# Block masks as bytes, block choice after a head's last mask tiles, first head's loads issued sooner

### What is the reference?

```python
k_mean = k_blocks.mean(axis=3)                      # 16 blocks of 256 keys, 8 heads of 128
s_blk = einsum('bhqd,bhnd->bhqn', qc, k_mean)
s_blk = where(blk_ids < blk, s_blk, -inf)
_, sel = top_k(s_blk, 3)
...
p = softmax(concatenate([s_sel, s_own]))            # s = q . k * dh**-0.5, causal in the own block
out = einsum(p_sel, v_sel) + einsum(p_own, v_own)
```

### What was edited?

The DRAM scratch for the block choice, its turned copy in SBUF and the masks become unsigned bytes instead of bf16; the tiles that they multiply stay bf16. The three steps of the next head's block choice come after the multiplies of units 36, 38 and 39 instead of 30, 33 and 36; the inversion of the first half's sums comes behind the last unit instead of unit 34. For the first head, the load of kT_scr, a bias load, and the first three masks are issued before the last store of values, and the load of v_scr after it.

```diff
--- before.py
+++ after.py
@@ -6,6 +6,7 @@
 
 F32 = mybir.dt.float32
 BF16 = mybir.dt.bfloat16
+U8 = mybir.dt.uint8
 AF = mybir.ActivationFunctionType
 ALU = mybir.AluOpType
 AX = mybir.AxisListType
@@ -142,7 +143,7 @@
     out_d = nc.dram_tensor("out", [8, 128, 2048], F32, kind="ExternalOutput").ap()
     kT_d = nc.dram_tensor("kT_scr", [8, 128, 4096], BF16).ap()
     v_d = nc.dram_tensor("v_scr", [8, 128, 32, 128], BF16).ap()
-    sel_d = nc.dram_tensor("sel_scr", [8, 128, 128], BF16).ap()
+    sel_d = nc.dram_tensor("sel_scr", [8, 128, 128], U8).ap()
     den_d = nc.dram_tensor("den_scr", [8, 2, 4, 512], F32).ap()
     rec_d = nc.dram_tensor("rec_scr", [8, 2, 512], F32).ap()
 
@@ -208,7 +209,7 @@
         memT = P(24, 4096).rearrange("p (k m) -> p k m", k=16)
         m_w = [1024 - 128 * g for g in range(8)]
         m_off = [2 * sum(m_w[:g]) for g in range(8)]
-        mask = P(0, 9216)
+        mask = P(0, 4608).bitcast(U8)
         bsb = P(24, 1024, F32)
         mvt = [otmp[:, 128 * i:128 * i + 128].bitcast(BF16) for i in range(2)]
         pT = [P(kb, 512) for kb in (*range(28, 40), *range(18, 22))]
@@ -218,7 +219,7 @@
         sm = P(48, 128, F32).rearrange("p (t n) -> p t n", t=8)
         sel = P(48.5, 128, F32).rearrange("p (t n) -> p t n", t=8)
         top8 = P(49, 64, F32).rearrange("p (t e) -> p t e", t=8)
-        selb, selT = P(49.25, 128), P(49.5, 128)
+        selb, selT = P(49.25, 128), P(49.5, 64).bitcast(U8)
         mtmp = P(50, 512, F32)
         dsb = [P(52 + 2 * i, 512, F32) for i in range(2)]
         qT = [P(56 + 2 * i, 1024) for i in range(2)]
@@ -389,6 +390,20 @@
 
         def sp_program(h):
             e = Engine(h)
+            def load_kt(hd):
+                h.dma_start(out=kt_sb[hd % 2], in_=kT_d[hd]).then_inc(l_kt[hd % 2].handle, l_kt[hd % 2].up(hd, by=16))
+
+            def load_vh(hd):
+                h.dma_start(out=vh_sb[hd % 2], in_=v_d[hd]).then_inc(l_vh[hd % 2].handle, l_vh[hd % 2].up(hd, by=16))
+
+            def load_mask(hd, g):
+                if hd >= 1:
+                    e.wait_ge(dve_msk, hd - 1, max(i for i, u in enumerate(UNITS) if any(k[0] == g for k, _, _ in u[2])))
+                e.wait_ge(st_sel, hd)
+                src = sel_d[hd].rearrange("(n t) q -> n (t q)", t=8)[2 * g:2 * g + 2, 128 * g:1024].partition_broadcast(128)
+                dst = mask[:, m_off[g]:m_off[g] + 2 * m_w[g]].rearrange("p (a w) -> p a w", a=2)
+                h.dma_start(out=dst, in_=src).then_inc(l_mask[g].handle, l_mask[g].up(hd, by=16))
+
             e.wait_ge(l_vg[1][7])
             h.dma_start(out=past_s[:], in_=past_d.rearrange("p (t n) -> p t n", t=8)).then_inc(l_past.handle, l_past.up(by=16))
             h.dma_start(out=addc[:], in_=addc_d.rearrange("p (t n) -> p t n", t=8)).then_inc(l_addc.handle, l_addc.up(by=16))
@@ -418,37 +433,22 @@
                     h.dma_start(out=v_d[4 * half:4 * half + 4, :, n0:n0 + 3, :].rearrange("h p n d -> p h n d"), in_=vst[g % 2][:, 4 * half:4 * half + 4]).then_inc(
                         s.handle, s.up(g, by=16))
                     if g == 7 and half == 0:
+                        for i in range(4):
+                            e.wait_ge(st_ko[i], 4 + i)
+                        e.wait_ge(st_k[0], 6)
+                        e.wait_ge(st_k[1], 7)
+                        e.wait_ge(pe_kv, "v", 7, 2, 0)
+                        load_kt(0)
+                        e.wait_ge(pe_proj, "mv", 7, 1)
+                        h.dma_start(out=bsb, in_=bs_d.partition_broadcast(128)).then_inc(l_bs.handle, l_bs.up(by=16))
                         store_sel(h, e, 0)
-
-            def load_kt(hd):
-                h.dma_start(out=kt_sb[hd % 2], in_=kT_d[hd]).then_inc(l_kt[hd % 2].handle, l_kt[hd % 2].up(hd, by=16))
-
-            def load_vh(hd):
-                h.dma_start(out=vh_sb[hd % 2], in_=v_d[hd]).then_inc(l_vh[hd % 2].handle, l_vh[hd % 2].up(hd, by=16))
-
-            def load_mask(hd, g):
-                if hd >= 1:
-                    e.wait_ge(dve_msk, hd - 1, max(i for i, u in enumerate(UNITS) if any(k[0] == g for k, _, _ in u[2])))
-                e.wait_ge(st_sel, hd)
-                src = sel_d[hd].rearrange("(n t) q -> n (t q)", t=8)[2 * g:2 * g + 2, 128 * g:1024].partition_broadcast(128)
-                dst = mask[:, m_off[g]:m_off[g] + 2 * m_w[g]].rearrange("p (a w) -> p a w", a=2)
-                h.dma_start(out=dst, in_=src).then_inc(l_mask[g].handle, l_mask[g].up(hd, by=16))
-
-            for i in range(4):
-                e.wait_ge(st_ko[i], 4 + i)
-            e.wait_ge(st_k[0], 6)
-            e.wait_ge(st_k[1], 7)
-            e.wait_ge(pe_proj, "mv", 7, 1)
-            h.dma_start(out=bsb, in_=bs_d.partition_broadcast(128)).then_inc(l_bs.handle, l_bs.up(by=16))
-            e.wait_ge(pe_kv, "v", 7, 2, 0)
-            load_kt(0)
-            for g in range(3):
-                load_mask(0, g)
-            e.wait_ge(pe_kv, "v", 7, 2, 1)
+                        for m in range(3):
+                            load_mask(0, m)
             for half in range(2):
                 e.wait_ge(st_vo[half])
                 for p in range(2):
                     e.wait_ge(st_v[p][half], 6 + p)
+            e.wait_ge(pe_kv, "v", 7, 2, 1)
             load_vh(0)
             for g in range(3, 8):
                 load_mask(0, g)
@@ -1226,15 +1226,14 @@
                         qc_in(0)
                     if ui == 10 and hd >= 1:
                         finish(hd - 1, 1)
-                    if ui == 34:
-                        invert_sums(hd, 0)
                     if nxt < 8:
-                        if ui == 30:
+                        if ui == 36:
                             past_scores(nxt)
-                        elif ui == 33:
+                        elif ui == 38:
                             three_best(nxt)
-                        elif ui == 36:
+                        elif ui == 39:
                             seen_blocks(nxt)
+                invert_sums(hd, 0)
                 take_sums(hd, 1)
                 if nxt < 8:
                     turned_sel(nxt)
```

### Where does the old version spend its time?

One profiled execution on the slowest core, in us unless ns is written; L12 is line 12 of the kernel. 1 busy time (PEld: TensorE's weight loads), 2 busy tenths in 40 slices (PEclk: granted clock), 3 DMA queues, 4 the chain that ended last, 5 costly groups with the idle time before them and its releaser, 6 DMA issues.

```text
span 1687.8 us, 24023 instructions; the slowest of 8 cores (1678.2 to 1687.8 us)
## 1 busy us (share of the span) xinstructions
PE 1653.2 (98%) x8696; PEld 803.2 (48%) x8696; DVE 630.6 (37%) x1202; ACT 401.3 (24%) x692; POOL 114.9 (7%) x221
## 2 busy tenths in 40 slices
PE   8999999999999899999999999999999999999997
PEld 4444555555555444444444444444444444444443
DVE  2882112111112245555455435421221311312587
ACT  2210100001001455666555422411011011011000
POOL 3100000000000000000000010011110111100000
PEclk9999999999999999999999999999999999999999
DMA  9997254444463765577667362447566474442831
GB/s 139 179 169 134 67 100 90 90 87 89 90 125 67 165 147 149 129 158 164 145 134 159 64 106 38 82 75 115 86 95 111 75 131 71 77 78 45 257 148 75
DMA packets 80722, 190.08 MB, mean 113 GB/s; under 512 B 12704, under 2 KB 42016, under 8 KB 74720
## 3 DMA queue, kind: packets, MB, share of 16 engines
q0 software_dynamic: 31248, 110.18, 40.5%
q1 hardware_dynamic: 49360, 78.36, 16.2%
HBM read 273.09 MB, written 25.59 MB: 177 GB/s over the span
## 4 chain that ended last, share of the span: by engine, by line
PE 91%; DMA 5%; DVE 1%; issue 1%; ACT 1%; POOL 0%; SPq 0%; DVEq 0%; ACTq 0%; POOLq 0%
PE ps L585 38%; PE ps L785 10%; PE ps L640 10%; PE ps L625 7%; PE ps L795 7%; PE ps L561 3%; PE ps L569 3%; PE ps L680 3%; PE ps L665 3%; DMA R_P<-wmv 3%; DMA R_MG<-v_scr 1%; PE ps L633 1%; PE ps L551 1%; PE ps L543 1%; DMA R_MG<-wBvg 1%
## 5 line engine op out<-in xcount | busy, mean ns | idle before, releaser
L585 PE MATMUL ps<-R_XT,R_P 128*128 128x512 bf16 x3072 | 704.0, 379 | 1.6 <-DVE R_P L1215 0.9
L585 PEld LDWEIGHTS ps<-R_XT,R_P 128*128 128x128 bf16 x3072 | 297.8, 98 | 347.6 <-issue 6.1
L785 PE MATMUL ps<-R_Y,R_P 128*128 128x512 bf16 x768 | 168.4, 379 | 0.0
L640 PE MATMUL ps<-R_MG,R_P 128*128 128x512 bf16 x768 | 168.1, 379 | 0.0
L902 ACT ACTIVATE R_P<-ps 128x512 bf16<-128x512 f32 (+2 forms) x320 | 160.4, 563 | 31.9 <-PE ps L665 27.0
L625 PE MATMUL ps<-R_P,R_Y 128*128 128x384 bf16 x1024 | 167.7, 326 | 0.0
L937 ACT ACTIVATE R_P<-ps 128x512 f32<-128x512 f32 x96 | 57.3, 597 | 418.2 <-PE ps L585 418.1
L1287 DVE TENSOR_TENSOR rden<-ps,R_P 128x512 f32<-128x512 f32 x32 | 22.1, 692 | 320.1 <-PE ps L785 320.1
L1179 DVE TENSOR_TENSOR R_P<-R_P 128x512 bf16<-128x512 bf16 (+2 forms) x336 | 115.9, 374 | 45.0 <-ACT R_P L902 40.1
L625 PEld LDWEIGHTS ps<-R_P,R_Y 128*128 128x128 bf16 x1024 | 100.2, 98 | 67.1
L680 PE MATMUL ps<-R_P,R_MG 128*128 128x512 bf16 (+3 forms) x432 | 115.3, 309 | 13.3 <-DVE R_P L1179 7.7
(11 more groups left out here) (124 smaller groups left out, 1110.9 us busy)
## 6 DMA issues: line engine op xcount, KB each, us to landing
R_P<-wA POOLq DMA_DIRECT2D x96, 512.0 KB, 6.1
R_P<-xc POOLq DMA_DIRECT2D x8, 1536.0 KB, 14.6
R_P<-wbr POOLq DMA_DIRECT2D x48, 256.0 KB, 5.4
R_MG<-kT_scr SPq DMA_DIRECT2D x8, 1024.0 KB, 5.1
R_MG<-v_scr SPq DMA_DIRECT2D x8, 1024.0 KB, 9.2
kT_scr<-R_P SPq DMA_DIRECT2D x8, 768.0 KB, 4.2
v_scr<-R_P SPq DMA_DIRECT2D x16, 384.0 KB, 2.7
R_Y<-wA POOLq DMA_DIRECT2D x8, 512.0 KB, 18.0
```

The costliest lines, as they stand in the source:

```text
L585: i = h.matmul(PS[bank_of[name]][:, :], lhsT=ws[sl][:, kc, :], rhs=xT[:, kc, half * 512:(half + 1) * 512], start=kc == 0, stop=kc == 15)
L640: i = h.matmul(PS[b][:, :], lhsT=xc[g % 2][:, kc, t * 128:(t + 1) * 128], rhs=wB[:, half, kc, :], start=kc == 0, stop=kc == 15)
L785: i = h.matmul(PS[b][:, :], lhsT=wbr_sb[fc % 2][br][:, kc, :], rhs=Y[:, br * 8 + kc, half * 512:(half + 1) * 512], start=kc == 0, stop=kc ...
```

### What were the times without the change?

| what | before |
|---|---|
| time, median of 3 runs | 1690.33 us |
| time of the profiled execution | 1689.36 us |
| its span, slowest core | 1687.8 us |
| all cores' spans | 1678.2 to 1687.8 us |
| PE busy | 1653.2 us (98%) |
| DVE busy | 630.6 us (37%) |
| ACT busy | 401.3 us (24%) |
| DMA queues, share of 16 engines | 40.5% and 16.2% |
| chain that ended last | PE 91%, DMA 5%, DVE 1% |

### What did the forecast say?

TensorE was taken to bound the kernel, so only its waits counted: 1690.3 - 5.5 (first head's loads) + 3.5 (byte masks net of the moved choice) = 1688 us, range 1678 to 1702.

### Faster or slower?

Run time stayed within half a per cent, up by 0.33%.

The changed kernel is slightly slower: the ratio of its runs to those of the kernel before is 1.0033 (95% interval 1.0021 to 1.0045), or +5.6 us on 1690.1 us.

The account below looks back on a forecast made before the run.

Parts of the forecast that it names:

- the byte mask takes the multiply off the fast rate: VectorE's mask multiplies in attention: 0.26 us more for each of 24 full tiles per head, about 9 us per head.
- just fit: Run of full tiles: slow multiplies fit 0.65 us starts; copies put VectorE up to 1 us behind; it paces the last third.
- Its own way to the other side: VectorE's backlog, uncovered by four tiles of lag, costs 3 us per head, 1709 us; over 2% slower had chance 0.04.
- moving the choice gives about 1 us a head: Block choice moved behind the last tiles: gives back about 1 us per head; net 0.4 us lost per head.
- the 4.7 us wait for v_scr goes: First head: TensorE's wait for the v_scr load nearly goes, 4.5 us plus 1 us of slow matmuls, 5.5 us gained.
- the later inversion of the sums is off the path: Inversion of sums, moved later in each head: claimed off the path, with no term in the sum.

### Why was the prediction wrong?

**The main cause.** The kernel got 0.33% slower because the byte masks cost more than the rest of the change gives. Done alone on the kernel before, the byte masks made it 1.09% slower, 18 us (ratio 1.0088 to 1.0129). Taken out of the changed kernel with the inversion of the sums in its old place, they moved the ratio from 1.0028 to 0.9937, 15 us. The mechanism is VectorE's rate: the multiply of a 128x512 tile takes 686 ns with a byte mask and 431 ns with a bf16 mask. Back to back, such multiplies start 0.60 us apart, and TensorE, which needs 0.43 us for a tile's two matmuls where nothing else stands between them, then runs at VectorE's pace. The other parts give back less: moving the block choice alone gave 0.44%, 7.4 us; the early loads alone gave nothing that can be measured (1.0002, 0.9988 to 1.0016).

**Said: the byte mask takes the multiply off the fast rate, 0.26 us for a full tile. Right.** It measured 0.255 us. The Trainium skill, Vector Engine (DVE) Microarchitecture Reference, section "5.1 Performance modes — why throughput varies by op and dtype", says that a two-source operation runs at two elements a cycle only where both sources and the destination are 2-byte types. By that rule one byte operand of three is enough to lose the rate, and the trace agrees: 686 ns is close to the 692 ns of the f32 rows.

**Said: the slow multiplies "just fit" where they start 0.65 us apart, fall behind by up to 1 us at the copies, and set the pace in the last third of a head; about 1.4 us a head before the choice's gain, 0.4 us after it. The places were right and the price was too low: this step failed.** The bytes cost 2.4 us a head (50.0 against 47.6 us with all else equal; 2.8 us with the choice in its old place, 51.6 against 48.8). From the first turned choice to the last value matmul that is 409.5 against 390.9 us on one core, 18.6 us. A head with bytes and one with bf16 masks, all else equal, were set side by side matmul by matmul. TensorE loses 0.46 us once, 25 us after the turned choice, where VectorE is late from the narrower tiles of the first half and the completion of the head before (0.68 and 0.69 us, between the multiplies). In the run of full tiles that projection matmuls pad to 0.65 us, it indeed loses nothing. Behind them, where no projection pads the tiles, it loses nearly 2 us: there a full tile costs up to 0.60 instead of 0.43 us. The prediction named this stretch but didn't multiply it out. Its own way to the other side, a backlog of 3 us in each head and 1709 us, is close to what the bytes do by themselves: 2.8 us a head and 1708.5 us.

**Said: moving the choice gives about 1 us a head. Right, and worth a little more.** Alone it took a head from 48.8 to 47.6 us.

**Said: the 4.7 us wait for v_scr goes, 5.5 us gained. Right on the wait, wrong on the time; the second step that failed.** The price was fair for the core that waited: its first stretch was 6.2 us longer than that of the undisturbed cores, the wait of 4.7 us and 1.5 us around it, with the granted clock at 0.50 for 3.4 us from about the end of the wait on. The kT_scr load was issued 10.9 us sooner and the first mask 2 to 5 us sooner, where the prediction had some 7 us for both. The wait went on every core, also with bf16 masks, by the order of the loads; with byte masks and the old order one core of eight still waited, 0.9 us. But the early loads alone left the time at 1.0002 of before: the head after the first became long on five of eight cores, with VectorE waiting up to 2.9 us for the reciprocals of the sums (rec_scr). Only half of the cores had a long first stretch, and the time is that of the slowest, so a wait that moves to another core's next head saves nothing. Added to the late choice, the early loads moved the ratio from 0.9956 to 0.9937, and the intervals overlap.

**Said: the later inversion of the sums is off the path. Wrong, and it is luck that its net is small here.** The inverted sums go to DRAM and back through the same queue as the stored choice and the masks, in program order. With the first half's inversion last, everything behind it in the queue moves back by about 4 us, the second half's reciprocals too, although their own inversion was not moved. VectorE then waits for them amid the next head's multiplies: 11.5 us over eight cores in the changed kernel, none with the inversion back at unit 34. (It also waits 45.6 us for the first half's at the end of their own head; 15 heads with that wait are no longer than usual.) With the inversion back, the 13 heads that had been over 0.4 us longer than the shortest of their place were gone, and the usual head grew by 0.45 us; the two balance (ratio 1.0033 against 1.0028, intervals overlapping). With bf16 masks, whose loads are twice as large, the same late inversion costs 0.7%: ratio 1.0006 instead of 0.9937, with 25 long heads instead of 8.

**The sum.** The prediction took off 5.5 us for the loads and about 8 for the choice, and added some 11 us for the bytes (1.4 us in each of eight heads) and nothing for the inversion: 2.3 us faster. (0.4 us in each of eight heads would be 3.2 us; it wrote 3.5.) By the runs, late choice and early loads together give 0.63%, 10.6 us instead of 13.5; the bytes on top of them cost 0.91%, 15.4 us instead of 11; the late inversion 0.05%, 0.8 us, which is not clear of noise. Together that is 0.33% slower. The measured time lies inside the stated range of 1678 to 1702 us; the direction was wrong, because the gains came out smaller and the cost larger than counted. The parts don't add in every order: alone, bytes, choice and loads make 1.09 - 0.44 + 0.02 = 0.67%, and together 0.28%, since with byte masks the late choice is worth more (with the early loads, heads fall from 51.6 to 50.0 us).

### What carries over to other kernels?

A smaller type for one operand is no saving where VectorE reads it: check the rate of the whole operation first, by a row of the same size at the slower rate. To judge whether an engine that is "only 37% busy" can take slower work, compare the two engines' time for one tile in each stretch of the head (here 0.60 against 0.65 us where projections pad the tiles, and 0.60 against 0.43 us where none do), multiply by the tiles, and add the engine's other work in that window. A step that is moved later on VectorE is off the path only if nothing that it feeds, and nothing that is queued behind it, has to be back amid the next head. Where a transfer's wait is removed on some cores, look at the slowest core of the new trace before counting it.

### What did the runs show of the hardware that was not expected?

- A 2 KB store (rec_scr) can take long if large loads are in front of it. Its load back is issued only when it has landed. Right behind three mask loads that was a median of 7.9 us after its issue in the kernel before, up to 17.1 us with the early loads, and 5.7 us with the inversion at unit 34 and masks of half the size; the store for the first half of the sums, issued 8.5 us or more behind the last large load, took a median of 1.6 us in the kernel before. The Trainium skill, DMA: Bandwidth & Descriptors, section "Queues, rings and completion order", says that each DMA engine consumes a ring's descriptors in order. The trace agrees with that as far as it goes; that it is the cause, and not the 95% load of the DMA engines by all queues, was not tested apart.
- Halving the mask bytes made the kernel less uneven, not faster: with the late inversion, VectorE's waits for rec_scr, without the last head's own, were 105.6 us over the eight cores with bf16 masks and 57.1 us with bytes, and the cores' spans were spread over 21.7 us against 6.5 us.
- A wait of TensorE can cost more than itself. On core 1 of the kernel before, behind the 4.67 us wait for v_scr, the granted clock was 0.50, the lower of its two levels (1.2 GHz), and a matmul with 384 columns took 0.52 us instead of 0.33. The seven long heads of the kernel with byte masks alone each hold such a stretch of 3.4 us. The window on core 1 (us; busy of PE, PEld, DVE, ACT, POOL; granted clock; DMA share; GB/s):

```profile
581.60:584.80 3.20, 2.90 (x11) 1.44 (x12) 0.71 (x2) 0.98 (x2) 0.00 (x0) 0.50 0.82 204
```
- Eight equal programs on eight cores differ by where their transfers happen to fall: with bf16 masks, the late choice, the early loads and the inversion at unit 34, undisturbed cores ended at 1669.8 to 1670.9 us and the slowest at 1683.3 us in the same execution.
